# A third buffer for turned spectra, the keys' mean as a scalar_tensor_tensor, and filter blocks as three fp32r products

### What does this kernel compute?

```python
h = jnp.sin(freq * (h @ filt_w2 + filt_b2))        # hidden layer of the implicit filter, 64 wide
h = h @ filt_w3                                     # filter taps, forward and backward halves
h_fwd, h_bwd = h[:, :HY_WIDTH] * decay, h[:, HY_WIDTH:] * decay
kf = jnp.fft.rfft(jnp.concatenate([h_fwd, h_bwd[::-1]], axis=0), axis=0)
zf = jnp.fft.rfft((v * x1).astype(F32), n=2 * L, axis=1)
y = jnp.fft.irfft(zf * kf[None], n=2 * L, axis=1)[:, :L] + z * filt_bias
...
k = concatenate([k_nope, k_rope], -1)               # 64 + 32 a head, 8 heads
k = k * lax.rsqrt(jnp.mean(k * k, axis=-1) + EPS) * k_norm_w
```

### What was edited?

Spectra go to one of three `turned` buffers instead of two, so ScalarE waits for products that are one segment older. The keys' mean in `key_sums`, and the queries' product `qhr`, leave the tensor_scalar form for scalar_tensor_tensor and tensor_tensor. A filter block, one fp32 product before, becomes three fp32r products of halves; ScalarE makes the high halves and VectorE the low ones of the 64-row-pair table `hst` (in three pieces) and of `w3`. For that, VectorE does the rotary key work behind the low halves, and ScalarE takes the first decay and the last table piece behind the query latents.

```diff
-        turned = [at(f"turned{s}", 2 * HW, 57344 + 4096 * s) for s in range(2)]
+        turned = [at(f"turned{s}", 2 * HW, a) for s, a in enumerate((57344, 61440, 90112 + 6 * 4 * HW))]
+        PIECES = [(0, 8), (8, 10), (10, 12)]
...
             def filter_block(n):
...
-                mm(bank(0), cols(hst, n, P), w3[:, :], start=True, stop=True)
+                pe.wait_ge(w_lo, 2 * CT + high_piece(n)[0] + 2)
+                high = high_piece(n)[1]
+                mm(bank(0), high, w3h[:, :], start=True, stop=False)
+                mm(bank(0), high, w3l[:, :], start=False, stop=False)
+                mm(bank(0), cols(hstl, n, P), w3h[:, :], start=False, stop=True)
...
+            def table_high(s):
+                if s == 0:
+                    act.wait_ge(w3_in, 48)
+                    act.wait_ge(hst_ready, 1)
+                    act.wait_ge(kv_mm, TT)
+                    fn(w3h[:, :], w3[:, :], ACT.Copy).then_inc(w_hi, 1)
+                if s == 2:
+                    act.wait_ge(ql_mm, 1)
+                a, b = PIECES[s]
+                fn(hsth[s][:, :], hst[:, a * P:b * P], ACT.Copy).then_inc(w_hi, 1)
...
                     s = LAG_OF.index(n)
-                    if s >= 2:
-                        act.wait_ge(prod_done, 2 * (s - 1))
+                    if s >= 3:
+                        act.wait_ge(prod_done, 2 * (s - 2))
+                    elif s == 2:
+                        act.wait_ge(z_mm, 2)
...
             for t in range(TT):
                 latent_square(t)
+            table_high(0)
+            table_high(1)
             act.wait_ge(kvt_mm, 1)
             fn(kvnT[:, :], ps[:, 0:T], ACT.Identity, scale=par("kv_a")).then_inc(kvt_ev, 1)
-            decay(0)
             skip_rows()
             query_latent_out()
+            decay(0)
+            table_high(2)
             gate_middle()
...
             def key_sums(t):
...
-                ts(k, k, krss[:, t:t + 1], 1.0 / QK, ALU.add, ALU.mult).then_inc(kms_ready, 1)
+                V_.scalar_tensor_tensor(k, k, krss[:, t:t + 1], share[:, :], ALU.add, ALU.mult).then_inc(kms_ready, 1)
...
+            def table_low(s):
+                dve.wait_ge(w_hi, 2 * CT + s + 2)
+                if s == 0:
+                    tt(w3l[:, :], w3[:, :], w3h[:, :].bitcast(F32), ALU.subtract).then_inc(w_lo, 1)
+                a, b = PIECES[s]
+                tt(hstl[:, a * P:b * P], hst[:, a * P:b * P], hsth[s][:, :].bitcast(F32), ALU.subtract).then_inc(w_lo, 1)
+            table_low(0)
+            table_low(1)
...
-                V_.tensor_scalar(r, r, qr[0:n, s:s + 1], None, ALU.mult).then_inc(ql_norm, 1)
+                tt(r, r, qr[0:n, s:s + 1].broadcast_to([n, NH]), ALU.mult).then_inc(ql_norm, 1)
...
                 if n == 0:
+                    table_low(2)
                     gate_sides()
```

More of the change, by code:

```diff
@@ L132, in build @@
         xsum = at("xsum", TT, 7968)
+        share = at("share", NH, 8064)
         XH = at("XH", KD * T, 8192, F32R)
@@ L157, in build @@
         hst = at("hst", LAGS, 168960)
+        hstl = at("hstl", LAGS, 168960, F32R)
+        hsth = [at(f"hsth{s}", n * P, a, F32R) for s, (n, a) in enumerate(((8, 49152), (2, 167936), (2, R0 + 27648)))]
+        w3l, w3h = at("w3l", HW, 175104, F32R), at("w3h", HW, 79872, F32R)
         fhid = hst[0:64, :]
@@ L207, in build @@
         qsq = at("qsq", NH * QK, R0 + 4096 * 6)
-        qlsq = at("qlsq", 2 * TO, 79872)
+        qlsq = at("qlsq", 2 * TO, R0 + 30720)
         qrope = at("qrope", 2 * NH * ROPE, R0 + 4096 * 7)
@@ L376, in filter_bank, with high_piece @@
             return bank(3 + n if layer else 6 + n % 2)
+        def high_piece(n):
+            s, first = ((0, 0), (1, 8), (2, 10))[(n >= 8) + (n >= 10)]
+            return s, cols(hsth[s], n - first, P)
+        PIECES = [(0, 8), (8, 10), (10, 12)]
         def raw_in(r):
@@ L640, in filter_block @@
                 if n == 0:
-                    pe.wait_ge(w3_in, 48)
-                    pe.wait_ge(hst_ready, 1)
                     pe.wait_ge(kvn_ready, 2)
@@ L1188, in spectrum_out @@
                     s = LAG_OF.index(n)
-                    if s >= 2:
-                        act.wait_ge(prod_done, 2 * (s - 1))
-                    fn(turned[s % 2][:, 0:HW], bank(2), ACT.Identity, scale=par("sign", 1)).then_inc(b_ev, 1)
-                    fn(turned[s % 2][:, HW:], bank(1), ACT.Identity, scale=par("sign", 0)).then_inc(b_ev, 1)
+                    if s >= 3:
+                        act.wait_ge(prod_done, 2 * (s - 2))
+                    elif s == 2:
+                        act.wait_ge(z_mm, 2)
+                    fn(turned[s % 3][:, 0:HW], bank(2), ACT.Identity, scale=par("sign", 1)).then_inc(b_ev, 1)
+                    fn(turned[s % 3][:, HW:], bank(1), ACT.Identity, scale=par("sign", 0)).then_inc(b_ev, 1)
             def key_tile(g, t):
@@ L1437, in _ @@
             G.memset(warm[:, :], 0.0).then_inc(const_ready, 1)
+            G.memset(share[:, :], 1.0 / QK).then_inc(const_ready, 1)
             pool.wait_ge(const_ready, 1)
@@ L1627, in _ @@
             ts(krss[:, :], krss[:, :], QK * EPS, None, ALU.add, ALU.bypass).then_inc(rot_step, 1)
[L1628 to L1639, removed]
             def filter_block(n):
@@ L1656, in key_sums @@
                 dve.wait_ge(k_red, t + 1)
-                ts(k, k, krss[:, t:t + 1], 1.0 / QK, ALU.add, ALU.mult).then_inc(kms_ready, 1)
+                if t == 0:
+                    dve.wait_ge(const_ready, 3)
+                V_.scalar_tensor_tensor(k, k, krss[:, t:t + 1], share[:, :], ALU.add, ALU.mult).then_inc(kms_ready, 1)
             def segment(s):
@@ L1663, in segment @@
                 dve.wait_ge(b_ev, 2 * sum(k <= m for k in LAG_OF))
-                tt(turned[s % 2][:, :], ps[:, BANK:3 * BANK], turned[s % 2][:, :], ALU.add).then_inc(seg_ready, 1)
+                tt(turned[s % 3][:, :], ps[:, BANK:3 * BANK], turned[s % 3][:, :], ALU.add).then_inc(seg_ready, 1)
             def products(s):
@@ L1669, in products @@
                 dve.wait_ge(seg_ready, s + 1)
-                a = turned[s % 2]
+                a = turned[s % 3]
                 z = ps[:, 3 * BANK:5 * BANK].rearrange("p (r c) -> p r c", r=2)
@@ L1708, in _ @@
             tt(brow[32:33, :], fbias[32:33, :], brow[32:33, :].bitcast(F32), ALU.subtract).then_inc(lag_ready, 1)
+            dve.wait_ge(rows_in, 112)
+            dve.wait_ge(ropek_in, 16)
+            kr = kv3[:, :, KVL:]
+            tb, sw, H = heads(ropek, 64), heads(rswap, ROPE), ROPE // 2
+            tt(kr, kr, krw[:, :].unsqueeze(1).broadcast_to([P, TT, ROPE]), ALU.mult).then_inc(rot_step, 1)
+            dve.wait_ge(rot_step, 2)
+            tt(sw[:, :, 0:H], kr[:, :, H:], tb[:, :, ROPE:ROPE + H], ALU.mult).then_inc(rot_step, 1)
+            tt(sw[:, :, H:], kr[:, :, 0:H], tb[:, :, ROPE + H:], ALU.mult).then_inc(rot_step, 1)
+            dve.wait_ge(rot_step, 4)
+            tt(kr, kr, tb[:, :, 0:ROPE], ALU.mult).then_inc(rot_step, 1)
+            dve.wait_ge(rot_step, 5)
+            tt(kr, kr, sw, ALU.add).then_inc(rot_done, 1)
             def query_latent(s):
```

### What does the profiler show before the change?

The page is one execution under the profiler, slowest core; times in us unless marked ns, Lnnn a source line. Parts: engine busy times, 40 slices in busy tenths (PEclk is TensorE's granted clock), DMA queues, the critical chain, the costliest instruction groups (busy, mean ns, idle before and its releaser), DMA issues. The chain is left out here.

```text
span 491.6 us, 7402 instructions; the slowest of 8 cores (487.8 to 491.6 us)
## 1 busy us (share of the span) xinstructions
PE 477.7 (97%) x2938; PEld 405.2 (82%) x2938; DVE 331.9 (67%) x416; ACT 255.8 (52%) x439; POOL 111.8 (23%) x80
## 2 busy tenths in 40 slices
PE   8999999999999999999899999999999999999996
PEld 5688687888899965544445999999999999999996
DVE  1570489746335165999995566666999986676766
ACT  3596544422123566877775122255676665555554
POOL 0000140000000142788896410033222222000000
PEclk9899999999999999999999999999999999999999
DMA  7999811202023200000002900309887897878701
GB/s 174 315 306 279 246 47 44 97 1 85 1 85 130 92 0 2 0 1 1 1 0 78 327 39 1 129 1 321 283 255 221 272 295 260 275 246 260 239 31 53
DMA packets 19414, 67.53 MB, mean 137 GB/s; under 512 B 2610, under 2 KB 3731, under 8 KB 19124
## 3 DMA queue, kind: packets, MB, share of 16 engines
q1 hardware_dynamic: 19380, 67.06, 43.6%
HBM read 66.40 MB, written 0.66 MB: 136 GB/s over the span
## 5 line engine op out<-in xcount | busy, mean ns | idle before, releaser
L1495 DVE TENSOR_TENSOR wsl<-ring,wsh 128x1024 fp32r<-128x1024 f32 x69 | 90.7, 1337 | 22.6 <-ACT wsh L1254 22.4
L1254 ACT ACTIVATE wsh<-ring 128x1024 fp32r<-128x1024 f32 x69 | 72.8, 1057 | 36.7 <-PE ps L934 36.7
L933 PE MATMUL ps<-xwp,wsh 128*128 128x320 f32 x256 | 66.4, 347 | 0.0
L933 PE MATMUL ps<-hidp,wsh 128*128 128x320 f32 x256 | 66.1, 346 | 0.0
L934 PE MATMUL ps<-xwp,wsl 128*128 128x160 f32 x256 | 60.4, 236 | 0.0
L934 PE MATMUL ps<-hidp,wsl 128*128 128x160 f32 x256 | 60.4, 236 | 0.0
L565 PE MATMUL ps<-XH,wh 128*128 128x512 f32 (+1 forms) x192 | 50.4, 371 | 1.5 <-DVE uraw L1495 0.8
L1418 POOL TENSOR_TENSOR Y<-Y,prod 128x512 f32<-128x512 f32 (+1 forms) x30 | 48.7, 1638 | 11.4 <-DVE prod L1495 9.6
L934 PEld LDWEIGHTS ps<-xwp,wsl 128*128 128x128 f32 x256 | 48.9, 191 | 0.0
L934 PEld LDWEIGHTS ps<-hidp,wsl 128*128 128x128 f32 x256 | 48.9, 191 | 0.0
L565 PE MATMUL ps<-XL,wh 128*128 128x512 f32 (+1 forms) x192 | 48.4, 361 | 0.0
(11 more groups left out here) (246 smaller groups left out, 948.2 us busy)
## 6 DMA issues: line engine op xcount, KB each, us to landing
ring<-ring SPq DMA_DIRECT2D x81, 512.0 KB, 5.2
xraw<-xT SPq DMA_DIRECT2D x8, 640.0 KB, 11.8
xtok<-xtok SPq DMA_DIRECT2D x10, 512.0 KB, 7.4
ring<-wz SPq DMA_DIRECT2D x8, 512.0 KB, 9.8
early<-ring SPq DMA_DIRECT2D x3, 512.0 KB, 4.5
wql<-wql SPq DMA_DIRECT2D x1, 1024.0 KB, 4.9
plew<-plew SPq DMA_DIRECT2D x1, 1024.0 KB, 13.6
fmask<-mask SPq DMA_DIRECT2D x2, 384.0 KB, 12.4
```

The lines of the kernel that those rows point to most:

```text
L933: mm(out, cols(wsh[i % SPLIT], k, P), moving, start=k0 + k == 0, stop=k0 + k == last)
L1254: fn(wsh[i % SPLIT][:, :], raw_tile(r)[:, :], ACT.Copy).then_inc(ws_hi, 1)
L1495: return V_.tensor_tensor(out, a, b, op)
```

### What were the times without the change?

| what | value |
|---|---|
| the profiled execution, its own time | 493.46 us |
| its span on the slowest core (others from 487.8) | 491.6 us |
| TensorE matmul busy | 477.7 us (97%) |
| VectorE, ScalarE, GpSimd busy | 331.9, 255.8, 111.8 us |
| the loop, from the first filter block to the last spectrum | 179.1 to 266.2 us |
| 220 to 240 us: TensorE, VectorE, ScalarE, GpSimd busy of 20 us | 18.76, 19.15, 16.13, 18.50 |
| granted TensorE clock there | 1.00 |
| the queries' `qhr` product by a column (tensor_scalar, 128x8; 32x8) | 1.26 us; 0.21 us |
| start of the first product by the second spectrum to that of the eighth | 198.82 to 254.67 us |

### Faster or slower?

The edit hardly moved the run time (+0.37%).

The changed kernel takes 495.26 us (median of 12 runs) against 493.3 us of the kernel before in the same session. The ratio is 1.0037 with a 95% interval of 1.002 to 1.0055: a little slower, where 487.2 us was forecast. The profiled execution took 496.67 us; its slowest core, core 1, spans 494.6 us. Ratios, intervals and medians of core spans leave out the executions in which the cores of one die, or of both, ran at a lower granted clock than usual (one of the 12 of the kernel before, 562.52 us).

What follows compares the result with a forecast made beforehand. VectorE was taken to set the loop's pace, GpSimd and TensorE close behind. From 492.7 us, 5.4 came off for the rounds and 0.5 for filter blocks, 0.4 was added for the last piece: about 487.2 us, range 484.0 to 491.5.

Steps and rivals of the forecast that it cites:

- the 1.3 us that VectorE waits for ScalarE's copies into `turned`: In the loop, VectorE's waits for ScalarE's `turned`, 1.3 us, were to go with the third buffer.
- 5.2 us from the small operations: In the loop's VectorE work, new forms escape GpSimd's additions: ten `kss` operations save 4.2 us, `qhr` 1.0 us.
- that VectorE sets the pace: In the loop, about 204 to 252 us, VectorE was taken as the pacing engine, busy 19.15 of 20 us.
- Rounds of 7.2 us: Loop rounds from about 8.0 to 7.2 us, saving 5.4 us; 7.05 before allowing for GpSimd and interlocking waits.
- A filter block as three fp32r products: About 0.75 us in place of 0.95, 0.2 us a block; 0.5 us counted, at the last two or three blocks.
- The low halves and the moved rotary work: Low halves add about 2.8 us to VectorE, some 2.4 us ahead of the loop where moved rotary work makes room.
- the last piece: The last piece of the low halves on VectorE was to be exposed, costing 0.4 us.
- the late first decay: First decay some 2 us later, hidden by the query products that hold TensorE until 187 us.
- What follows the loop: The part of the kernel behind the loop was to keep its length.
- The strongest way to the other side: First `dec` and splits delay loop start 4 to 6 us, GpSimd holds rounds near 7.8: 496 us; slower by over 1%: 0.06.

### Why was the prediction wrong: an unpriced wait, and a saving that wasn't there?

- **The main cause of the outcome.** The third buffer for turned spectra lies over a tile that TensorE still reads for the second spectrum of z, so ScalarE's first copy into it waits for that spectrum. That held ScalarE 3.9 us and VectorE 3.8 us, and the first round of products took 11.76 us in place of 8.15. It was shown from both sides. In the kernel before, the third buffer alone gave a ratio of 1.007 (1.0035 to 1.0104). In the changed kernel, letting the buffer come in one segment later took the stretch from the first products to the sample scores (80.2 to 81.6 us) down to 76.4 us on seven of eight cores, and the time to 491.18 and 491.35 us beside 492.73 before; on another chip the ratio was 0.999 (0.9976 to 1.0005) against 1.0037.
- **The step that failed first.** The prediction counted the third buffer as pure gain: it took off the 1.3 us that VectorE waits for ScalarE's copies into `turned`, and put the buffer's new wait for the second spectrum of z, which stands in the diff, at nothing. Before the change that spectrum ended 4.0 us after ScalarE's copy began. The five small waits did go, but with the stall gone too the third buffer was worth only 0.6 us (stretch 77.0 us with two buffers, 76.4 with three).
- **What was left without the stall.** The stretch shrank by 1.5 us (77.9 to 76.4) and the way to it by 0.2 to 0.3, so the change would have gained 1.8 us where the forecast had 5.5. The median core span of those two executions says the same: 486.8 us in place of 488.6. So the stall is not the whole miss.
- **The term that was mis-sized: 5.2 us from the small operations.** The prediction saw rightly that the keys' mean on VectorE (128x8, 0.63 us on average, 0.23 at its shortest) ended with GpSimd's additions. It then laid this to the tensor_scalar form, because "a tensor_tensor of the same loop doesn't stretch so". But the tensor_tensor in its rows, the addition into `turned`, reads one of its inputs from PSUM, as do `prod` and `kb`; the new form has both in SBUF. It took 7.0 us in place of 6.3 and still ended within 0.03 us of GpSimd's additions. The queries' small product did fall, from 1.33 to 0.15 us, but the product behind it rose from 0.96 to 1.93. With the stall away, old and new forms differed by 0.4 us of the stretch, in place of 5.2.
- The Trainium skill, SBUF — State Buffer, section "SBUF: two separate sides", says that a VectorE operation with two SBUF inputs and a GpSimd operation that reads SBUF shut each other out for a whole instruction, whichever starts second waiting. By that rule scalar_tensor_tensor of two SBUF tensors could not escape. The trace agrees for the additions: the keys' mean ended at 225.33 us, the additions at 225.30, and the reduction (one SBUF input) stayed at 0.68 us under the same additions. It does not agree everywhere: in the kernel before, the queries' product `qf` began 0.10 us after GpSimd's power `rk`, which reads SBUF too, and both kept their lengths (0.96 and 1.64 us).
- **The step beneath it: that VectorE sets the pace, so that what is cut from its work shortens the rounds.** With the keys' mean left out altogether, 6 to 7 us of VectorE's instructions, the stretch shrank by 0.9 us. Part of the wait for GpSimd moved to the next operations with two SBUF inputs: two pairs of rotary products of the queries took 1.57 and 2.21 us in place of 0.50. The eighth products still came 2.0 us earlier, but behind the seventh TensorE held the pace (11.2 us from one spectrum of z to the next, with the mean and without), and 0.9 us was left. VectorE's 19 busy of 20 us held waits inside instructions, which a busy share doesn't tell apart from work. Rounds of 7.2 us were forecast; from the second to the eighth products they took 7.85 us after the change and 7.97 before.
- **What held.** A filter block as three fp32r products was forecast 0.2 us shorter; from the start of the product before it to that of the row behind it took 1.64 us in place of 1.81. The low halves and the moved rotary work stayed hidden, the last piece too, which was forecast to cost 0.4 us: the way from the key latents' mean to the first products took 29.4 us in place of 29.6. VectorE's 2.2 us wait for the late first decay was hidden under the query products. What follows the loop kept its length (214.9 and 215.0 us). All the change but the third buffer gave a ratio of 0.9988 (0.9965 to 1.0011), with 0.9 us less in the stretch.
- **The strongest way to the other side** was named as a start of the loop 4 to 6 us late, with GpSimd holding the rounds near 7.8 us, at 496 us. The rounds did stay at 7.85 us, but the start was not late. That the time came close to that number is luck: the stall of the third buffer stood in for the late start.

### What carries over to other kernels?

A new buffer laid over memory in use brings a wait for that memory's last reader; find that reader in its engine's order and compare its time with that of the first write, before counting what the buffer saves. If it comes late, give the early uses to the old buffers. Before rewriting an operation that ends with another engine's, ask which operands the two share a path for, and look for an instruction in the trace that has the new form's operands in the same places; a wait that one instruction escapes may be taken by the next.

### What did the runs show of the hardware?

- A VectorE operation with two SBUF inputs that met GpSimd's additions stood until an addition ended: 0.96 us became 1.93 and 2.00, 0.95 became 1.92, and a pair that takes 0.50 took 1.57 and 2.21. GpSimd's `rk` went from 1.64 to 2.36 us when `qf` stood first. Operations with a PSUM input or a single SBUF tensor kept 0.68 and 1.21 us. The old tensor_scalar form, with one SBUF tensor and a column, waited too; which of its properties made it wait, no run separates. Beside `rk`, begun 0.10 us earlier, `qf` kept its 0.96 us.
- After TensorE had been idle for 1.5 to 1.7 us in front of a spectrum of z, the granted clock fell to 0.50 of full speed on some cores and stayed at 1.00 on others: three of eight fell in the changed kernel, one of eight with the third buffer one segment later (on each of two chips), two of eight with the old forms. That cost those cores 1.1 us. No core fell there in the kernel before (idle for 1.04 us), with two buffers (1.15 to 1.19 us), or with the third buffer alone (1.5 us).
- The same followed the stall, where TensorE was idle for 2.47 us. In the changed kernel on core 1 the granted clock was 0.76 of full speed from 206 to 210 us, and a pair of matmuls that takes 1.02 us took 1.91, as at the lower of its two levels (1.2 GHz). Seven of the eight cores show such a drop between 202 and 214 us. The granted clock per stretch, TensorE among the engines:

```profile
202.00:206.00 4.00, 2.99 (x11) 1.49 (x11) 0.67 (x1) 0.92 (x2) 2.53 (x3) 1.00 0.00 0
206.00:210.00 4.00, 2.55 (x9) 1.73 (x10) 3.44 (x7) 4.00 (x13) 1.39 (x1) 0.76 0.00 0
210.00:214.00 4.00, 4.00 (x12) 1.93 (x11) 3.59 (x5) 2.02 (x4) 4.00 (x3) 0.81 0.00 2
```

(Columns: stretch and its length, busy us of TensorE, its weight loads, VectorE, ScalarE and GpSimd, then granted clock, DMA share and GB/s.) Core 7 had the same idle time and no drop, and its first round took the same 11.76 us, so the drop has no part in the 3.6 us; the round behind it took up to 0.3 us longer on the other cores.
